# Modulation rows regrouped, three equal expert buffers, and a 0/1 matrix that picks the first rows

## The diff under test

- Up front only the 4 units of shift and scale for the first norm are multiplied. The other 8 units of a layer's modulation are read inside that layer, with the 4 of the next one; the recurrent mixer so reads 24 units where it read 16.
- The expert stage has three equal weight buffers (both halves of the ring, and `mix`), used in turn by experts and extras alike. Their first loads are ordered by the time at which the places come free, and each `down` matrix is issued one block late.
- The rows of the first two experts are picked by matmuls with a 0/1 matrix `chosen` out of the token rows in SBUF; the other pairs are read back from DRAM into three buffers. Reads and stores of unused extras are skipped. The DRAM clearing is issued later and also covers the extras' output rows.
- TensorE's order in a block becomes: gate and up of block n with the transposes of block n-1 inside, rows of a later pair, down of block n-1.
- The sums of squares of the second norm are interleaved with the output projection (both layers of the first stack, and the attention). The last row part of each MLP signals after each two output tiles. In the recurrent mixer the modulation's columns are formed ahead of `out`'s addition.
- A combined table of Ln and Exp is loaded by hand at five places.

```diff
-WIDE = AU + 4
+EARLY = 4
+LATE = AU - EARLY
+WIDE = LATE + AU + 4
...
+BUFFERS = 3
+BLOCKS = [(e, False) for e in range(2)]
+for x in range(XB):
+    BLOCKS += [(2 * x + 2, False), (2 * x + 3, False), (x, True)]
...
-            for u in range(12):
...
+            for u in range(EARLY):
                 sp.dma_start(flat_slot(u, SLOT), unit_rows(ada[0], D * 512 * u, SLOT)).then_inc(ring_full[u % SLOTS], 16)
...
+                for n, j in ((1, 1), (1, 2), (0, 0), (0, 1), (2, 0), (2, 1), (2, 2), (0, 2), (1, 0)):
+                    if n == 2:
+                        if j == 0:
+                            sp.wait_ge(DV.sem, DV.at("yb3", l))
+                    else:
+                        sp.wait_ge(PE.sem, PE.at(LAST_USE_OF_SLOT[3 * n + j], l))
+                    load(n, (j,))
+                held = None
+                for n in range(BUFFERS, NB):
...
+                    load(n, (0, 1), which)
+                    if held:
+                        load(*held)
+                    held = (n, (2,), which)
+                load(*held)
...
+                def first_pair():
+                    pe.wait_ge(AC.sem, AC.at("rows3", l))
+                    pe.wait_ge(DV.sem, DV.at("one hot", l))
                     for k in range(KT):
+                        for t in range(TT):
+                            ins = pe.matmul(banks[5 + k // 4][:, P * (k % 4):P * (k % 4) + P], tok[:, t, P * k:P * k + P],
+                                            chosen[:, t, :], start=(t == 0), stop=(t == TT - 1))
...
+                first_pair()
+                for n in range(NB):
+                    gate_up(n, range(0, 6))
+                    if n:
+                        hidden_rows(n - 1)
+                    gate_up(n, range(6, KT))
+                    if n in PAIR_BEHIND:
+                        token_rows(PAIR_BEHIND[n])
+                    if n:
+                        down(n - 1)
+                hidden_rows(NB - 1)
+                down(NB - 1)
...
+                    if i == 1:
+                        norm2 = job("norm2")
+                    if i:
+                        squares(i - 1)
+                squares(3).then_inc(PE.sem, PE.one("norm2"))
...
+                for t in range(TT):
+                    ts(chosen[:, t, :], count, at[:, t:t + 1], None, ALU.is_equal)
+                dve.drain()
+                for t in range(TT):
+                    ins = stt(chosen[:, t, :], count, at[:, TT + t:TT + t + 1], chosen[:, t, :], ALU.is_equal, ALU.add)
+                ins.then_inc(DV.sem, DV.one("one hot"))
```

More of the change, by code:

```diff
@@ L105, with mod_unit @@
 LAST_USE = [LAST_USE[u] if u in range(len(UNITS)) else u for u in RING]
-RING_UNITS = [UNITS[u] if u in range(len(UNITS)) else ("ada", D, 512 * int(u[3:]), 512) for u in RING]
+def mod_unit(j):
+    return ("ada now", D, 512 * (j + EARLY), 512) if j < LATE else ("ada next", D, 512 * (j - LATE), 512)
+RING_UNITS = [UNITS[u] if u in range(len(UNITS)) else mod_unit(int(u[3:])) for u in RING]
 STATIC_IN = [len(range(s, len(RING), SLOTS)) for s in range(SLOTS)]
@@ L314, in dve_steps @@
     s += ["ya0", "ya1"] + six("s") + ["p0", "p1", "ya2", "p2", "ya3", "p3", "p4", "p5"] + ["columns"] + four("yb")
-    s += [f"out{i}" for i in range(4)] + ["h2 0", "h2 1", "picked", "rows of tokens"] + X2
+    s += [f"out{i}" for i in range(4)] + ["h2 0", "h2 1", "picked", "rows of tokens", "one hot"] + X2
     return s
-TURNS = NE // 2
-BLOCKS = [(i, b) for i in range(TURNS) for b in range(3) if b < 2 or i < XB]
+BUFFERS = 3
+BLOCKS = [(e, False) for e in range(2)]
+for x in range(XB):
+    BLOCKS += [(2 * x + 2, False), (2 * x + 3, False), (x, True)]
@@ L322, with pair_of @@
 NB = len(BLOCKS)
-NUMBER = {ib: n for n, ib in enumerate(BLOCKS)}
+LOADS = [len(range(i, NB, BUFFERS)) for i in range(BUFFERS)]
+LAST_BLOCK = [i + BUFFERS * (LOADS[i] - 1) for i in range(BUFFERS)]
 STORES = [len(range(i, NB, 2)) for i in range(2)]
-RAW = [(i, b) for i in range(TURNS) for b in (0, 2) if b == 0 or (i % 2 == 0 and i < XB)]
-def moe_steps():
[L330 to L344, removed]
+def pair_of(n):
+    i, extra = BLOCKS[n]
+    return ("xx" if extra else "xp") + str(i - i % 2)
@@ new lines @@
+PAIRS = []
+PAIR_BEHIND = {}
+for n in range(NB):
+    if n + 2 < NB and BLOCKS[n + 2][1] and pair_of(n + 2) not in PAIRS:
+        PAIR_BEHIND[n] = pair_of(n + 2)
+    elif n + 1 < NB and not BLOCKS[n][1] and BLOCKS[n][0] % 2 and BLOCKS[n][0] + 1 < NE:
+        PAIR_BEHIND[n] = f"xp{BLOCKS[n][0] + 1}"
+    if n in PAIR_BEHIND:
+        PAIRS.append(PAIR_BEHIND[n])
+RAWS = [len(range(i, len(PAIRS), 3)) for i in range(3)]
+def moe_steps():
+    pe, act = ["xp0"], ["xp0"]
+    for n in range(NB):
+        pair = [PAIR_BEHIND[n]] if n in PAIR_BEHIND else []
+        pe += [f"hT{n - 1}"] * (n > 0) + [f"gu{n}"] + pair + [f"d{n - 1}"] * (n > 0)
+        act += [f"hT{n - 1}"] * (n > 0) + [f"sg{n}"] + pair + [f"out{n - 1}"] * (n > 0)
+    pe += [f"hT{NB - 1}", f"d{NB - 1}"]
+    act += [f"hT{NB - 1}", f"out{NB - 1}"]
+    return pe + four("yT"), act + ["y0", "y1"], [f"h{n}" for n in range(NB)] + ["y0", "y1"]
@@ L355, with mods_after, last_mod_unit @@
 R_GROUPS = [slice(4 * i, min(4 * i + 4, LT)) for i in range(3)]
-R_RING = [0, 1, "mod0", "mod1", 2, "mod2", "mod3", 3, "mod4", "mod5", 6, 7, "mod6", "mod7", 4, "mod8", "mod9", 5,
-          "mod10", "mod11", 8, "mod12", "mod13", 9, "mod14", "mod15", 10]
+MODS_AFTER, first = {}, 0
+for name, n in [("xr1", 2), ("xr5", 3), ("gelu1", 4), (f"ri{LT - 1}", 4), ("gelu5", 4), ("part0", 4), ("part1", 3)]:
+    MODS_AFTER[name] = range(first, first + n)
+    first += n
+def mods_after(name):
+    return [f"mod{j}" for j in MODS_AFTER.get(name, ())]
+R_RING = [0, *mods_after("xr1"), 1, 2, *mods_after("xr5"), 3, *mods_after("gelu1"), 6, 7, *mods_after(f"ri{LT - 1}"),
+          4, 5, *mods_after("gelu5"), 8, *mods_after("part0"), 9, *mods_after("part1"), 10]
 R_AT = {u: i for i, u in enumerate(R_RING)}
-def mod_unit(j):
-    return ("ada", P, KT, 0, 512 * j, 512) if j < AU else ("kv_ada_w_2", P, KT, 0, 512 * (j - AU), 512)
+def last_mod_unit(j):
+    if j < LATE + AU:
+        return ("ada", 2 + (j >= LATE), KT, 0, 512 * (j + EARLY - AU * (j >= LATE)), 512)
+    return ("kv_ada_w_2", 0, KT, 0, 512 * (j - LATE - AU), 512)
 R_LAST = [R_LAST[u] if u in range(len(R_UNITS)) else u for u in R_RING]
-R_UNITS = [R_UNITS[u] if u in range(len(R_UNITS)) else mod_unit(int(u[3:])) for u in R_RING]
-MODS_AFTER = {"xr3": (0, 1), "xr5": (2, 3), "gelu1": (4, 5), f"ri{LT - 1}": (6, 7), "gelu3": (8, 9), "gelu5": (10, 11)}
+R_UNITS = [R_UNITS[u] if u in range(len(R_UNITS)) else last_mod_unit(int(u[3:])) for u in R_RING]
 def r_jobs():
@@ L375, in r_jobs @@
             f"gelu{i}" for i in range(2, 6)]:
[L376 to L380, removed]
+        jobs += [(n, "act")] + [(m, None) for m in mods_after(n)]
+    jobs += [(n, None) for n in ["part0", *mods_after("part0"), "part1", *mods_after("part1")]]
+    outs = [(f"out{i}", "dve") for i in range(4)]
+    return jobs + outs[:2] + [("columns", "dve")] + outs[2:] + [("norm2", "act")]
 R_JOBS = r_jobs()
@@ L388 @@
 R_DVE = (["condition", "lambda", "x0", "x1", "x2", "x3", "h1 0", "h1 1"] + [f"conv{i}" for i in range(6)]
-         + ["ix0", "ix1", "ix2", "u0", "u1", "u2", "y0", "y1", "y2"] + [f"out{i}" for i in range(4)] + ["columns"] + H2
+         + ["ix0", "ix1", "ix2", "u0", "u1", "u2", "y0", "y1", "y2", "columns"] + [f"out{i}" for i in range(4)] + H2
          + ["h lo0", "h lo1"])
@@ L410 @@
 MLP_SLOTS = [[0, 1, 2, 3], [2, 3, 0, 1]]
-MLP_PARTS = [f"part{j}" for j in range(8)]
+MLP_PARTS = [f"part{j}" for j in range(7)] + [f"sum{o}" for o in range(3)] + ["part7"]
 MLP_SPLIT = [f"hi{j}" for j in range(4)], [f"lo{j}" for j in range(4)]
@@ L569, in program @@
         ring_full = [sem(f"ring_full{i}") for i in range(SLOTS)]
-        expert_full = [sem(f"expert_slot{i}_full") for i in range(SLOTS)]
-        extra_full = [sem(f"extra_expert_{n}_full") for n in ("gate", "up", "down")]
+        expert_full = [[sem(f"expert_{n}_{b}_full") for n in ("gate", "up", "down")] for b in range(BUFFERS)]
         cleared = sem("token_rows_cleared")
         scattered = sem("token_rows_scattered")
-        raw_full = sem("token_rows_of_block_full")
+        raw_full = [sem(f"token_rows_of_pair{i}_full") for i in range(3)]
         out_stored = [sem(f"expert_out{i}_stored") for i in range(2)]
         ys_full = [sem(f"expert_rows_of_tokens{i}_full") for i in range(TT)]
-        P0 = Steps(sem("prologue_pe"), [f"row{u}" for u in range(5)] + ["norm"] + [f"row{u}" for u in range(5, AU)]
-                   + ["columns"])
+        P0 = Steps(sem("prologue_pe"), ["row0", "row1", "norm", "row2", "row3", "columns"])
         A0 = Steps(sem("prologue_act"), ["c", "sq", "trig", "lb", "rows"])
@@ L618, in program @@
         y_rows = nc.dram_tensor("expert_out_rows", (CAP * (NE + XB), D), F32, kind="Internal").ap()
-        R_BASE = [2 + 2 * PER_LAYER[i] for i in range(SLOTS)]
```

(176 more changed lines are left out.)

183 lines of the change are left out of this document (74 added, 109 removed).

## What the kernel has to compute

```python
mod = c_act @ ada_w[l] + ada_b[l]                      # 6 vectors of 1024
h = rmsnorm(x, norm1_g[l]) * (1.0 + sc1) + sh1
x = x + g1 * token_mix(h, ...)
h = rmsnorm(x, norm2_g[l]) * (1.0 + sc2) + sh2
x = x + g2 * grouped_moe(h, ...)                       # top 2 of 16 experts for each token
...
for e in range(N_EXPERTS):
    he = jax.nn.silu(t @ w_gate[e]) * (t @ w_up[e])
    y = y + combine[:, e:e + 1] * (he @ w_down[e])
```

## The kernel as it stood

| | us |
|---|---|
| median of 3 runs | 2100.7 (2098.97 to 2101.8) |
| profiled execution: time / span | 2101.24 / 2099.4 |
| TensorE busy | 1885.4 (90%) |
| TensorE's mean granted clock | 0.944 of full speed |
| chain that ended last | TensorE 83%, DMA 7%, VectorE 4%, issue 2% |

### Profiler output for the unedited kernel

How to read it: one execution, slowest core, us unless ns; L and a number is a source line. 1 busy time by engine, 2 the same in 40 slices (tenths; PEclk the granted TensorE clock), 3 DMA queues, 4 the chain that set the end, 5 groups by cost and what they waited for, 6 DMA issues and landing times.

```text
span 2099.4 us, 26022 instructions
## 1 busy us (share of the span) xinstructions
PE 1885.4 (90%) x10456; PEld 1309.5 (62%) x10456; DVE 582.5 (28%) x1087; ACT 534.3 (25%) x923; POOL 81.1 (4%) x137
## 2 busy tenths in 40 slices
PE   4799998588999599999499998599979999987998
PEld 1467767333333467768333333477779997677998
DVE  1134142200000235141200000323155542235554
ACT  1001231111111200231111111315045442444543
POOL 0000000010110100000011111000000000000000
PEclk8899999699999799999699999699989999998999
DMA  9976443699998756452699996677954553222450
GB/s 390 427 312 249 182 185 130 260 424 396 416 417 344 291 191 248 185 198 116 245 424 415 421 416 276 270 311 293 367 207 165 196 205 125 90 121 110 170 200 20
DMA packets 54478, 546.30 MB, mean 260 GB/s; under 512 B 7280, under 2 KB 11632, under 8 KB 23408
## 3 DMA queue, kind: packets, MB, share of 16 engines
q1 hardware_dynamic: 42656, 505.66, 59.9%
q0 software_dynamic: 11728, 39.33, 4.9%
HBM read 590.58 MB, written 27.79 MB: 295 GB/s over the span
## 4 chain that ended last, share of the span: by engine, by line
PE 83%; DMA 7%; DVE 4%; issue 2%; DVEq 1%; ACT 1%; POOL 1%; SPq 0%; POOLq 0%; ACTq 0%; PEldq 0%
PE bank L836 26%; PE bank L1113 14%; PE bank L1137 7%; PE bank L801 6%; PE bank L802 6%; PE bank L803 6%; PE bank L846 4%; DMA ring<-in_w_up 3%; DMA ring<-in_ada 3%; PE bank L1247 2%; PE bank L950 1%; PE bank L907 1%; PE bank L1316 1%; PE bank L1230 1%; PE bank L1087 1%
## 5 line engine op out<-in xcount | busy, mean ns | idle before, releaser
L836 PE MATMUL bank<-h_t,ring 128*128 128x256 f32 (+1 forms) x1824 | 409.5, 386 | 27.3 <-DVE h_t L1930 24.0
L836 PEld LDWEIGHTS bank<-h_t,ring 128*128 128x128 f32 (+1 forms) x1824 | 348.4, 192 | 84.5 <-issue 22.9
L801 PE MATMUL bank<-split_x,split_w 128*128 128x256 f32 x1024 | 289.3, 283 | 1.1 <-DVE split_w L2198 1.1
L802 PE MATMUL bank<-split_x,split_w 128*128 128x256 f32 x1024 | 288.9, 282 | 0.0
L803 PE MATMUL bank<-split_x,split_w 128*128 128x256 f32 x1024 | 288.7, 282 | 0.0
L1113 PE MATMUL bank<-ring,h_t 128*64 128x512 f32 x1024 | 233.3, 607 | 13.5 <-DMA ring<-in_w_up 9.8
L801 PEld LDWEIGHTS bank<-split_x,split_w 128*128 128x128 f32 x1024 | 194.9, 190 | 2.9 <-DVE split_w L2198 2.9
L802 PEld LDWEIGHTS bank<-split_x,split_w 128*128 128x128 f32 x1024 | 194.9, 190 | 0.0
L803 PEld LDWEIGHTS bank<-split_x,split_w 128*128 128x128 f32 x1024 | 194.8, 190 | 0.0
L2198 DVE TENSOR_TENSOR split_w<-ring,split_w 128x1024 fp32r<-128x1024 f32 x128 | 156.3, 1225 | 92.0 <-ACT split_w L1642 91.7
L1113 PEld LDWEIGHTS bank<-ring,h_t 128*64 128x64 f32 x1024 | 84.0, 140 | 147.7 <-issue 145.9
(11 more groups left out here) (306 smaller groups left out, 1795.0 us busy)
## 6 DMA issues: line engine op xcount, KB each, us to landing
ring<-in_ada SPq DMA_DIRECT2D x48, 2048.0 KB, 13.8
ring<-in_w_gate SPq DMA_DIRECT2D x32, 2048.0 KB, 12.7
ring<-in_w_up SPq DMA_DIRECT2D x32, 2048.0 KB, 17.6
ring<-in_w_down SPq DMA_DIRECT2D x32, 2048.0 KB, 15.2
ring<-in_mlp_w SPq DMA_DIRECT2D x32, 2048.0 KB, 8.7
ring<-in_w_in SPq DMA_DIRECT2D x16, 2048.0 KB, 8.7
mix<-in_w_gate SPq DMA_DIRECT2D x14, 2048.0 KB
mix<-in_w_up SPq DMA_DIRECT2D x14, 2048.0 KB
```

The lines of the kernel that those rows point to most:

```text
L801: pe.matmul(out, hi, x_hi, start=start, stop=False, **kw)
L802: pe.matmul(out, hi, x_lo, start=False, stop=False, **kw)
L836: ins = pe.matmul(bank[0:width, place * T:place * T + T], w_ap[:, k, c0:c0 + width], rhs[:, k, :], start=(k == 0), stop=(k == nk - 1))
```

## On the chip

Change in run time: -2.2%.

The changed kernel takes 2054.7 us (median of 4 runs, 2053.3 to 2056.74) against 2101.11 us before: ratio 0.9782, 95% interval 0.9765 to 0.9798, so 46 us less. Its profiled span is 2053.5 us, 45.9 us under that of before.

| stage | before, us | after, us | difference |
|---|---|---|---|
| up front, to the first h matmul | 81.4 | 41.0 | -40.4 |
| token mix with output projection and second norm, layer 1 / 2 | 289.3 / 290.1 | 289.4 / 289.9 | +0.1 / -0.2 |
| router to the first expert matmul, layer 1 / 2 | 34.6 / 34.7 | 27.0 / 27.3 | -7.6 / -7.4 |
| experts, layer 1 / 2 | 282.3 / 264.2 | 277.8 / 264.8 | -4.5 / +0.6 |
| gather and next norm, layer 1 / 2 | 30.6 / 42.5 | 29.3 / 38.8 | -1.3 / -3.7 |

What follows compares the result with a forecast made beforehand. TensorE was taken to bound most of the kernel, DMA the stretch up front. The terms -36 + 14 - 19 - 15 - 8 - 8 = -72 gave 2029 us; predicted 2030 us, range 2012 to 2055.

Steps and rivals of the forecast that it cites:

- the mixer: Recurrent mixer: TensorE is busy all 174 us there, so eight more modulation units add 14 us.
- the picked rows: From slot numbers to the first expert's matmuls: 16.1 us falls to about 6.5, so 9.5 us less per layer, 19 in all.
- the first layer's expert stage: Experts of layer 1: with a third expert loaded ahead and no unused extras' traffic, near the second layer's length, 15 us less.
- the sums of squares: Second norm after the projection: of 3.47 us about a quarter stays once interleaved, in three places, 8 us less.
- The front: Before the first layer, where DMA is the chain: eight modulation units fewer, at 4.5 us each, take away about 36 us.
- the Ln/Exp tables: Reloads of the Ln and Exp tables: perhaps 4 us less, an estimate.
- the MLP ends: Ends of the MLPs: perhaps 4 us less, an estimate.

## Looking back

### Why the prediction was right and wrong

Forecast were 2030 us, range 2012 to 2055; measured 2054.7, with single runs to 2056.74: faster, as said, but 46 us instead of 71. The sum was too hopeful in four of its terms: the mixer by 4.7 us, the picked rows by 4.0, the first layer's expert stage by 10.5 and the sums of squares by 11. The front gave 4.4 us more than forecast. What is left of the 45.9 us, some 8, is what the forecast put on the Ln/Exp tables and the MLP ends together, in part by luck, as the last paragraph of this section shows.

**The main cause of the gain was named.** The largest part of the gain is that eight of the first layer's 12 modulation units are no longer loaded and multiplied ahead of its first matmul. This was put at 36 us. The first layer's first matmul moved from 81.4 to 41.0 us, and with all 12 units back up front, and nothing else undone, it was at 81.2 again and the kernel took 2075.1 us. So of the 46 us, 20 are the net of this move: 40 gained where DMA set the pace (its engines 0.97 busy before), 19.6 given back in the recurrent mixer, where TensorE had no idle time. The term was too small because 4.5 us a unit, six units in 26.73 us, would be 471 GB/s; up front the DMA moved 403 GB/s, at which eight units of 2 MB take 41.6 us (an estimate from these two figures).

**The mixer was put at +14 us and cost +18.7.** TensorE's busy time there grew by 13.3 us, as reckoned; 5.4 us of idle time came on top, 3.3 of them waits for weights. The forecast counted only the multiplying of the eight added units, although it had the DMA engines' 0.75 share in view; it rose to 0.84.

**Picking the first rows by a 0/1 matrix was put at -19 us and brought -15.** The mechanism was right: reading those rows back from DRAM instead brought the stretch from router to first expert matmul from 27 back to 34.7 us in both layers and cost 14.4 us. The size was off because VectorE's steps, the picking matmuls (5.66 us, at a mean granted clock of 0.67) and the eviction take 8.5 us from the slot numbers to the first expert matmul, not 6.5.

**The first layer's expert stage was put at -15 us and brought -4.5.** The wrong step was that a third expert loaded ahead and less traffic for unused extras (the blocks for tokens beyond an expert's 64 rows) would bring it to the second layer's length. It went from 282.3 to 277.8 us; which part of the change brought the 4.5 us was not tried. Two used extras make six sets of weights follow each other without a pause, each 6.29 MB, so 14.6 us at the 430 GB/s seen there, against 11 to 12 us of matmuls; buffers of three blocks put the waits off but do not remove them. With the extras' weights never loaded, which leaves out part of the computation, the stage took 262 us and TensorE waited for no weights at all: 10.8 us of waits were gone, and 5.1 us of busy time, as the granted clock had fallen to 0.93 around the waits. A stage's mean load hid this: the DMA engines are at 0.89 over the stage, but at 1.01 for 75 us of it. The Trainium skill, "DMA: Bandwidth & Descriptors", section "Where 436 GB/s comes from", puts the ceiling of the fabric at 435 GB/s, with which the 430 agrees. It also says that the HBM side, at about 358 GB/s (a stack's rate shared by two cores), binds transfers between HBM and SBUF; here, where one core ran the program, 427 to 430 were held for 75 us, most of it loads of weights from HBM, so the measurement decides.

**Interleaving the sums of squares was put at -8 us and cost 1 us in each of three places.** The step that failed took the 3.47 us of these sums, behind the output projection, for time of which interleaving leaves only about a quarter. It is TensorE work, and moved into the projection, where TensorE is busy throughout, it lengthens that: two sums of 0.86 us now stand inside. Behind the projection most of that had run while VectorE and ScalarE finished the last tile. With the sums put back behind, projection to router took 37.7 us instead of 38.7.

**The Ln/Exp tables and the MLP ends were put at -4 us each, and both mechanisms hold; in the MLPs a cost that the forecast had not seen took the gain.** Projection to router took 39.0 us before the change and 37.7 with the sums behind and the table loaded: 1.3 us, one reload off the chain. No run puts the tables back alone, so their share of the whole is not shown. The Trainium skill, "ScalarE: Activation LUTs", section "What ACT_TABLE_LOAD costs", gives about 1283 ns for a load, and the trace of before shows 1.28 us each. It adds a drain of about 1380 ns for every switch to another set; the reload off the chain was worth 1.3 us in all, so here the measurement decides. With one signal at the end of the last row part, as before the change, the kernel took 2060.5 us, and its two MLPs were 2.3 and 2.0 us longer. But the change had made a tile 352 bytes longer and so moved the MLPs' operands: 1336 and 1335 matmuls in 160 us of the first and the last MLP, where there had been 1351 and 1366. With 160 bytes more in that tile it was 1366 and 1351, the first MLP fell from 191.5 to 188.0 us and the last from 197.2 to 194.9, and the kernel took 2044.95 us (0.9754 of before instead of 0.9782). That these 5.8 us were lost, and the whole term still came out near 8, is luck: other stages, the gather and norm behind the experts above all (1.3 and 3.7 us less), made up for it.

### What to carry to other kernels

Work moved out of a stretch that waits for DMA into one where the engine is always busy is not free: count its engine time, and the transfers it brings, in its new place; the same goes for small matmuls slipped into a busy projection. Judge a stream of weights by the stretches in which its transfers follow each other without a pause, not by its mean over the stage. After a change that resizes a tile, compare the rate of the matmuls in stages that the change did not touch, and in all of them: here one MLP alone would have shown a gain over the kernel before (1366 against 1351) that the other takes back.

### What the runs showed of the hardware

The rate of the MLPs' matmuls (128x128 weights, 256 columns, fp32r, each with its own weight load) hangs on where their operands lie in SBUF. At the full granted clock they came 119.8 ns apart in both MLPs with a tile of 600 elements ahead of them. With 640 elements, 160 bytes more, they came 117.1 ns apart in the first MLP (160 us / 1366) and 118.4 in the last (160 us / 1351); with 512 elements, before the change, 118.4 and 117.1. From 600 to 640 elements this is 5.8 us over the two MLPs in the traces, and 5.9 us by the whole kernel's ratios (0.9782 - 0.9754, times 2101), whose intervals overlap a little. What makes the difference between the two MLPs of one kernel is open.
